# GpSimd makes the low parts of two weight units behind the mixer, instead of the vector engine

## The chip, the cores and the metric

The kernel runs on 1 core of one Trainium2 chip. The metric is the device time of one execution in microseconds (us), as the median of several runs. In the text, DVE is the vector engine, ACT is ScalarE, POOL is GpSimd, PE is TensorE and SP is the queue that issues the weight loads.

## The reference, cut to what matters

One step of a decoder trunk of two layers, on 256 prompt rows and 8 sample rows of width 1024, in float32. Each layer has three parts, and each part ends in a layer norm over the residual:

```python
x = layer_norm(ALPHA * x + 0.5 * (1.0 + g1)[:, None] * swiglu(h, ffn1_wgu, ffn1_wdown), ln_g[0], ln_b[0])
h = modulate(x, s2, sc2)
proj = jnp.einsum('bld,de->ble', h, w_in)
...
mix = jnp.einsum('ble,ed->bld', jnp.concatenate([y_pool, y_lru], axis=-1), w_out)
x = layer_norm(ALPHA * x + (1.0 + g2)[:, None] * mix, ln_g[1], ln_b[1])
h = modulate(x, s3, sc3)
x = layer_norm(ALPHA * x + 0.5 * (1.0 + g3)[:, None] * swiglu(h, ffn2_wgu, ffn2_wdown), ln_g[2], ln_b[2])
```

The middle part is the mixer: a product with `w_in`, a pooling branch and a recurrent branch, and a product with `w_out`.

## The kernel before

**Products.** Every float32 product is made of three TensorE passes: the weight and the activation are each split into a high part (`w_hi`, `m_hi`) and a low part (`w_lo`, `m_lo`), and `product` (L480) sums high by high, low by high and high by low in a PSUM bank. The activations lie transposed: 128 features of a tile on the partitions, and 264 columns (256 prompt rows and 8 samples).

**Units.** The weights come in units of up to 128 x 2048 elements, 78 units a layer, numbered through by g: 21 of the first `w_gu`, 12 of `w_down`, 6 of `w_in`, 6 of `w_out` (39 to 44 in the first layer), 21 of the second `w_gu` (45 to 65) and 12 of `w_down`. A unit passes through three slots of `raw`, `w_hi` and `w_lo`, slot g modulo 3. SyncE loads it into `raw` (`load_unit`, L300) once the low part of unit g - 3 is made. ScalarE copies it into `w_hi` (`split`, L787 and L794) once it has landed and unit g - 3 has been multiplied. The vector engine subtracts `raw` - `w_hi` into `w_lo` (`split`, L993 and L998), which increments the semaphore `lo_split`. `ready(eng, g)` (L292) waits until `lo_split` has counted unit g; the count stands for the unit's number, so low parts have to be made in the order of g. TensorE waits with it before a unit's products.

**The order** on every engine is written by hand. The end of the mixer is the place of the change, in `mixer` of the vector engine (L1251). There `residual` (L1058) makes each of the eight tiles of z out of a PSUM bank, with three instructions: L1062 multiplies the sample columns with the gate, from PSUM into the small tile `stmp`; L1063 makes the prompt columns, from PSUM, a gate and the tile of x; L1067 adds the samples' x to `stmp`. Tiles 0 and 1 come first, then the first sum `zsum` (L1375), and then the low part of the first `w_gu` unit (`split(g0 + 6)`, unit 45 in the first layer, 123 in the second). Then come tiles 2 to 7, of which 2 to 4 are added to `zsum` (L1387). TensorE makes the mean out of `zsum` and tiles 5 to 7 with a matrix of 1/1024 (L492), and after it turns rows of the states for the outputs (`turn_rows`, L688). The vector engine subtracts the mean from z (L1391, the centring), makes the coefficients of the next modulation (L1025 to L1027), and then the low part of the second `w_gu` unit (`split(g0 + 7)`, unit 46 or 124).

ScalarE has meanwhile its own order: the high parts of both units, a table load (L927), the four squares of the centred z (L807), the state rows (L933) and, when TensorE has summed the squares into the variance (L492 from `sq`), the root (L935). The vector engine's `normalise` (L1079) begins with the reciprocal of the root (L1085) and ends in the inputs of the next up phase. Behind it the vector engine makes the low part of unit 47 (L998).

**GpSimd** has few instructions: memsets and loads at the start, and `finish_x` (L420), which makes the new x out of z with two instructions a tile (L428, L430). Behind the mixer it waits in `finish_x(l, 1)` for the reciprocal and for the low part of unit 47 (`ready(pool, ...)`, L425).

Of the kernel before, what the change touches and what calls it, by code (L numbers as in the profile page):

```python
# [7 lines left out]
F32 = mybir.dt.float32  # L8
# [4 lines left out]
SLOTS = 3  # L13
# [22 lines left out]
def trunk(nc: bass.Bass, x_prompt, x_sample, state_pool, state_conv, state_rglru, c_prompt, c_sample,  # L36
# [23 lines left out]
    UNITS = 2 * (UP_UNITS + DOWN_UNITS) + IN_UNITS + OUT_UNITS  # L60
    UP = (0, UP_UNITS + DOWN_UNITS + IN_UNITS + OUT_UNITS)
# [6 lines left out]
    def width(g):  # L68

        u = g % UNITS  # L70
        if OUT <= u < UP[1]:
            return 4 * OUT_PLAN[u - OUT][1] * P
        if DOWN[0] <= u < IN or u >= DOWN[1]:
            return 14 * P
        return 16 * P
# [28 lines left out]
    with ExitStack() as ctx:  # L104
        def sb(name, shape, dt=F32, c=ctx):
            return c.enter_context(nc.sbuf_tensor(name, shape, dt))

        def sem(name):
            return ctx.enter_context(nc.semaphore(name))

        raw = sb("raw", [P, SLOTS, 16 * P])
        w_hi = sb("w_hi", [P, SLOTS, 16 * P], F32R)
        w_lo = sb("w_lo", [P, SLOTS, 16 * P], F32R)
# [79 lines left out]
        def ln_g_of(l, i):  # L193
            return pT[:, l, (NMOD + i) * DT:(NMOD + i + 1) * DT]
# [22 lines left out]
        lo_split = sem("lo_split")  # L217
# [7 lines left out]
        hi_split = sem("hi_split")  # L225
# [66 lines left out]
        def ready(eng, g):  # L292

            eng.wait_ge(lo_split, g + 1)
# [66 lines left out]
        @block.gpsimd  # L361
        def _(pool):
            pool.memset(ident[:], 0.0).then_inc(consts, 1)
            pool.memset(mean_w[:], 1.0 / D).then_inc(consts, 1)
            pool.memset(shift_w[:], 1.0 / (4 * P)).then_inc(consts, 1)
            pool.memset(cT[:], 0.0).then_inc(consts, 1)
            pool.memset(eps[:], EPS).then_inc(consts, 1)
            pool.memset(wg[:], 0.0).then_inc(consts, 1)

            for g, w in enumerate(WINDOWS):  # L370
                pool.memset(inv_head[:, g, w - 1:16], 1.0 / w).then_inc(consts, 1)
                for t in range(w - 1):
                    pool.memset(inv_head[:, g, t:t + 1], 1.0 / (t + 1)).then_inc(consts, 1)
            n = 6 + WT + sum(w - 1 for w in WINDOWS)
            pool.wait_ge(consts, n)
            pool.affine_select(out=ident[:], in_=ident[:], compare_op=ALU.not_equal, fill=1.0, base=0,
                               pattern=[[-1, P]], channel_multiplier=1).then_inc(consts, 1)

            def load(l, dst, src):
                pool.dma_start(dst, src).then_inc(param_landed[l], 16)  # L380

            lw = lambda a, l: a[l].rearrange("(r c) -> r c", c=P)
            nb, nl = NMOD * DT, 3 * DT

            def load_bias(l):
                for dst, src in ((p_rows[l][0:nb, :], lw(b_ada, l)),
                                 (p_rows[l][nb:nb + nl, :], ln_g[l].rearrange("i (r c) -> (i r) c", c=P)),
                                 (p_rows[l][nb + nl:nb + 2 * nl, :], ln_b[l].rearrange("i (r c) -> (i r) c", c=P))):
                    pool.dma_start(dst, src).then_inc(bias_landed, 16)

            def load_rows(l):
                load(l, q_rows[l][0:WT, :], lw(pool_scale, l))
                load(l, q_rows[l][WT:5 * WT, :], conv_w[l].rearrange("k (r c) -> (k r) c", c=P))
                for i, a in ((5, conv_b), (6, b_rg_a), (7, b_rg_x), (8, lru_lambda)):
                    load(l, q_rows[l][i * WT:(i + 1) * WT, :], lw(a, l))
                load(l, st_rows[l][0:B * BUF, :], state_pool[l].rearrange("b t d -> (b t) d"))
                load(l, r_rows[l][0:B * (CW - 1), :], state_conv[l].rearrange("b t d -> (b t) d"))
                load(l, r_rows[l][24:24 + B, :], state_rglru[l])

            def load_heads(l):  # L400
                pool.dma_start(wp[:], w_pool[l].rearrange("g c d -> c g d")).then_inc(heads_landed, 16)
                for k, a in enumerate((w_rg_a, w_rg_x)):
                    for e in range(2):
                        heads = a[l].rearrange("(m e) i j -> e i m j", e=2)[e]
                        pool.dma_start(wg[HD * e:HD * (e + 1), k, :, HD * e:HD * (e + 1)], heads)\
                            .then_inc(heads_landed, 16)

            load_bias(0)

            ready(pool, 1)  # L410
            load_rows(0)
            load_bias(1)
            load_rows(1)
            ready(pool, 5)
            load_heads(0)
            for l in range(DEPTH):
                pool.dma_start(pool_sample[l, :, 0:BUF - 1], state_pool[l, :, 1:BUF]).then_inc(stored, 16)
                pool.dma_start(conv_sample[l, :, 0:CW - 2], state_conv[l, :, 1:CW - 1]).then_inc(stored, 16)

            def finish_x(l, i):  # L420

                n = l * 3 + i
                pool.wait_ge(rstd_ready, n + 1)

                ready(pool, l * UNITS + (IN, UP[1], UNITS)[i] + 2)  # L425
                for m in range(DT):
                    pool.wait_ge(less_mean, n * DT + m + 1)
                    pool.tensor_tensor(x[:, m], z[:, m], rstd[:], ALU.mult).then_inc(x_scaled, 1)  # L428
                    pool.wait_ge(x_scaled, n * DT + m + 1)
                    pool.tensor_scalar(x[:, m], x[:, m], ln_g_of(l, i)[:, m:m + 1], ln_b_of(l, i)[:, m:m + 1],  # L430
                                       ALU.mult, ALU.add).then_inc(x_ready, 1)

            for l in range(DEPTH):
                finish_x(l, 0)
                if l + 1 < DEPTH:
                    pool.wait_ge(gate_mm, 2 * WT)
                    pool.wait_ge(pool_mm, WT)
                    load_heads(l + 1)
                finish_x(l, 1)
                pool.wait_ge(rows_ready, l + 1)  # L440
                a = BUF + B
                for dst, lo, hi in ((pool_prompt[l, 0], 32 - a, 32 - B), (pool_sample[l, :, BUF - 1], 32 - B, 32),
                                    (conv_prompt[l, 0], 64 - B - (CW - 1), 64 - B),
                                    (conv_sample[l, :, CW - 2], 64 - B, 64),
                                    (h_prompt[l], 96 - B - 1, 96 - B), (h_sample[l], 96 - B, 96)):
                    pool.dma_start(dst, s_rows[lo:hi, :]).then_inc(rows_stored, 16)
                if l + 1 < DEPTH:
                    finish_x(l, 2)

            pool.wait_ge(stored, DEPTH * 2 * 16)  # L450
            pool.wait_ge(rows_stored, DEPTH * 6 * 16)
# [528 lines left out]
        def _(dve):  # L980
# [12 lines left out]
            def split(g):  # L993
                if g >= ALL_UNITS:
                    return
                n = width(g)
                dve.wait_ge(hi_split, g + 1)
                dve.tensor_tensor(w_lo[:, g % SLOTS, 0:n], raw[:, g % SLOTS, 0:n],  # L998
                                  w_hi[:, g % SLOTS, 0:n].bitcast(F32), ALU.subtract).then_inc(lo_split, 1)
# [251 lines left out]
            def mixer(l, vector):  # L1251
# [65 lines left out]
                g0 = l * UNITS + IN  # L1317
# [17 lines left out]
                g0 = l * UNITS + OUT  # L1335
# [37 lines left out]
                n = l * 3 + 1  # L1373
                dve.wait_ge(evicted, n * DT + 2)
                own.did(dve.tensor_tensor(zsum[:], z[:, 0], z[:, 1], ALU.add))  # L1375
                split(g0 + 6)
                for m in (2, 3, 4, 5, 6, 7):
                    if m in (4, 7):
                        dve.wait_ge(units_done, g0 + (5 if m == 4 else 6))
# [11 lines left out]
                    dve.tensor_tensor(z[:, a:a + 2], z[:, a:a + 2], wide(bank[MEAN][:, 0:T], 2), ALU.subtract)\  # L1391
                       .then_inc(less_mean, 2)
                coefficients(l, 2)
                split(g0 + 7)
                dve.wait_ge(less_mean, (n + 1) * DT)

            dve.wait_ge(bias_out, 1)
# [13 lines left out]
            for l in range(DEPTH):  # L1411
                down_phase(l, 0)
                variance(l, 0)
                normalise(l, 0, (2, 4, 6))
                split(l * UNITS + IN + 2)
                mixer(l, l * NMOD + S3)
                normalise(l, 1, ())
                split(l * UNITS + UP[1] + 2)
                up_phase(l, 1)
                down_phase(l, 1)  # L1420
                variance(l, 2)
                if l + 1 < DEPTH:
                    normalise(l, 2, (2, 4, 6))
                    split((l + 1) * UNITS + 2)
                    up_phase(l + 1, 0)

            n = STATS - 1
# [46 lines left out]
```

## Time and profile before

| | us |
|---|---|
| median of 3 runs | 1042.57 |
| lowest and highest run | 1042.31, 1042.83 |
| the profiled execution | 1043.05 |
| its span, first to last instruction | 1041.0 |
| TensorE busy | 998.0 |
| vector engine busy | 620.6 |
| ScalarE busy | 453.7 |
| GpSimd busy | 110.6 |

The profile shows one execution. Busy times are the union of an engine's instructions. All times of rows are microseconds from the start of the span. A row of a timeline gives the start, the duration, the engine, the line, the operation, the tile that is written and those that are read, the shapes, how many instructions are merged into the row and, in brackets, how long the engine was idle before it and what ended that. The first layer's end of the mixer lies at 323 to 345 us, the second layer's at 816 to 838 us.

### The profile page before, as it was taken

Reading aid. Unit: us, or ns where it says so; the run is one execution under the profiler, and the core shown is the slowest. Engines: PE = TensorE matmul, PEld = TensorE weight load, DVE = VectorE, ACT = ScalarE, POOL = GpSimd, SP = SyncE. Lnnn points to the kernel's source line nnn. Section 1 sums busy time; section 2 is a strip of 40 time slices with the busy share of each in tenths; the row PEclk is TensorE's granted clock in tenths of the full one; section 3 lists DMA queues with packets and bytes.
Section 4 is the critical chain, followed back from the end, with each engine's and each line's share of the span. In section 5 each row is a group of like instructions: output and inputs, shape, how many; then the busy total and the mean of one; then the engine's idle time right before and its main releaser. Section 6 shows DMA issues by size and latency. Waiting matters only on the chain. (4 is left out here: it accounts for less than half of the span.)

```text
span 1041.0 us, 19646 instructions
## 1 busy us (share of the span) xinstructions
PE 998.0 (96%) x8532; PEld 941.3 (90%) x8532; DVE 620.6 (60%) x930; ACT 453.7 (44%) x548; POOL 110.6 (11%) x171
## 2 busy tenths in 40 slices
PE   4799999999999999999999999999999899999996
PEld 2599999998988899999989999999898889999995
DVE  1366454556898665454567645455689866555464
ACT  2254344334484554443345434433438454444332
POOL 1410000000510330000005000000060042000000
PEclk9799999999999999999999999999999999999998
DMA  9998877876548796867677796858462957664521
GB/s 301 303 312 237 263 222 283 319 251 231 222 134 294 224 301 186 272 220 277 209 208 234 215 308 184 303 180 306 162 235 100 306 148 219 182 192 159 181 86 42
DMA packets 266936, 234.60 MB, mean 225 GB/s; under 512 B 7327, under 2 KB 249113, under 8 KB 266834
## 3 DMA queue, kind: packets, MB, share of 16 engines
q1 hardware_dynamic: 264752, 229.70, 70.0%
q0 software_dynamic: 1792, 2.54, 0.9%
q8 instruction: 67, 1.10, 0.4%
q10 hardware_dynamic: 306, 1.12, 0.3%
q14 instruction: 19, 0.16, 0.0%
HBM read 232.06 MB, written 1.78 MB: 225 GB/s over the span
## 5 line engine op out<-in xcount | busy, mean ns | idle before, releaser
L481 PE MATMUL bank<-m_hi,w_hi 128*128 128x264 f32 x1664 | 477.7, 287 | 12.0 <-DVE m_lo L1106 6.1
L482 PE MATMUL bank<-m_lo,w_hi 128*128 128x264 f32 x1664 | 472.9, 284 | 0.0
L483 PE MATMUL bank<-m_hi,w_lo 128*128 128x264 f32 x1664 | 472.4, 284 | 0.0
L998 DVE TENSOR_TENSOR w_lo<-raw,w_hi 128x2048 fp32r<-128x2048 f32 (+2 forms) x156 | 339.5, 2176 | 204.2 <-ACT w_hi L794 203.6
L794 ACT ACTIVATE w_hi<-raw 128x2048 fp32r<-128x2048 f32 (+2 forms) x156 | 280.0, 1796 | 185.5 <-PE bank L483 158.6
L481 PEld LDWEIGHTS bank<-m_hi,w_hi 128*128 128x128 f32 x1664 | 314.5, 189 | 20.7 <-issue 13.3
L482 PEld LDWEIGHTS bank<-m_lo,w_hi 128*128 128x128 f32 x1664 | 314.8, 189 | 0.1
L483 PEld LDWEIGHTS bank<-m_hi,w_lo 128*128 128x128 f32 x1664 | 313.4, 188 | 0.0
L481 PE MATMUL bank<-h_hi,w_hi 128*128 128x264 f32 x672 | 193.7, 288 | 0.0
L483 PE MATMUL bank<-h_hi,w_lo 128*128 128x264 f32 x672 | 191.0, 284 | 0.0
L482 PE MATMUL bank<-h_lo,w_hi 128*128 128x264 f32 x672 | 190.8, 284 | 0.0
L850 ACT ACTIVATE h_hi<-h_full 128x264 fp32r<-128x264 f32 x84 | 35.7, 425 | 230.9 <-DVE h_full L1184 230.9
L481 PEld LDWEIGHTS bank<-h_hi,w_hi 128*128 128x128 f32 x672 | 126.4, 188 | 3.5 <-issue 3.3
L482 PEld LDWEIGHTS bank<-h_lo,w_hi 128*128 128x128 f32 x672 | 126.6, 188 | 0.2
L483 PEld LDWEIGHTS bank<-h_hi,w_lo 128*128 128x128 f32 x672 | 126.3, 188 | 0.0
L428 POOL TENSOR_TENSOR x<-z,rstd 128x264 f32<-128x264 f32 x40 | 37.3, 933 | 677.0 <-DVE w_lo L998 677.0
L1184 DVE TENSOR_TENSOR h_full<-gate_act,bank 128x264 f32<-128x264 f32 x84 | 35.9, 427 | 75.7 <-PE bank L483 75.7
L1187 DVE TENSOR_TENSOR h_lo<-h_full,h_hi 128x264 fp32r<-128x264 f32 x84 | 37.5, 446 | 41.3 <-ACT h_hi L850 41.3
L508 PE MATMUL bank<-ada_raw,cT 128*32 128x256 f32 x1024 | 60.4, 381 | 0.0
L848 ACT ACTIVATE gate_act<-bank 128x264 f32<-128x264 f32 x84 | 32.3, 385 | 46.9 <-PE bank L483 46.9
L508 PEld LDWEIGHTS bank<-ada_raw,cT 128*32 128x32 f32 x1024 | 30.7, 110 | 22.8 <-issue 2.8
L430 POOL TENSOR_SCALAR x<-x,pT 128x264 f32<-128x264 f32 x40 | 44.0, 1100 | 4.2
(207 smaller groups left out, 539.2 us busy)
## 6 DMA issues: line engine op xcount, KB each, us to landing
raw<-in_ffn_wgu_dram SPq DMA_DIRECT2D x168, 512.0 KB, 5.2
ada_raw<-in_w_ada_dram SPq DMA_DIRECT2D x72, 1024.0 KB, 9.2
raw<-in_ffn_wdown_dram SPq DMA_DIRECT2D x48, 512.0 KB, 3.6
raw<-in_ffn_wdown_dram SPq DMA_DIRECT2D x48, 384.0 KB, 4.3
raw<-in_w_in_dram SPq DMA_DIRECT2D x24, 512.0 KB, 4.5
raw<-in_w_out_dram SPq DMA_DIRECT2D x16, 384.0 KB, 5.4
raw<-in_w_out_dram SPq DMA_DIRECT2D x8, 256.0 KB, 6.8
x_rows<-in_x_prompt_dram ACTq DMA_DIRECT2D x1, 1024.0 KB
```

The source lines that it names most:

```text
L428: pool.tensor_tensor(x[:, m], z[:, m], rstd[:], ALU.mult).then_inc(x_scaled, 1)
L430: pool.tensor_scalar(x[:, m], x[:, m], ln_g_of(l, i)[:, m:m + 1], ln_b_of(l, i)[:, m:m + 1], ALU.mult, ALU.add).then_inc(x_ready, 1)
L481: pe.matmul(out, hi, r_hi, start=start, stop=False)
L482: pe.matmul(out, hi, r_lo, start=False, stop=False)
L483: mm = pe.matmul(out, lo, r_hi, start=False, stop=stop)
L508: mm = pe.matmul(b[32 * g:32 * g + 32, 0:SLICE], cT[:, k, :], ada_raw[:, c, first:first + SLICE], start=k == 0, stop=k == DT - 1, tile_pos ...
L794: act.activation(w_hi[:, g % SLOTS, 0:n], raw[:, g % SLOTS, 0:n], ACT.Copy).then_inc(hi_split, 1)
L848: act.activation(gate_act[:], bank[2 * (n % 3)][:, 0:T], ACT.Silu).then_inc(gate_read, 1)
L850: act.activation(h_hi[:, n], h_full[:], ACT.Copy).then_inc(h_hi_done, 1)
L998: dve.tensor_tensor(w_lo[:, g % SLOTS, 0:n], raw[:, g % SLOTS, 0:n], w_hi[:, g % SLOTS, 0:n].bitcast(F32), ALU.subtract).then_inc(lo_split, 1)
L1184: dve.tensor_tensor(h_full[:], gate_act[:], bank[2 * (n % 3) + 1][:, 0:T], ALU.mult)\
L1187: dve.tensor_tensor(h_lo[:, n], h_full[:], h_hi[:, n].bitcast(F32), ALU.subtract)\
```

## The change

In both layers the two low parts `split(g0 + 6)` and `split(g0 + 7)` leave the vector engine's `mixer`. GpSimd makes them, with the same subtraction of 128 x 2048 elements, in a new function `low_part`: it waits for the high part (`hi_split`) and for the low part of the unit ahead (`ready(pool, g - 1)`). They stand ahead of `finish_x(l, 1)`, and in the first layer behind the loads of the next layer's head weights. The vector engine waits for both, in a `ready` ahead of the low part of the third unit (47 or 125), so that `lo_split` keeps counting in order.

```diff
+            def low_part(g):
+
+                n = width(g)
+                pool.wait_ge(hi_split, g + 1)
+                ready(pool, g - 1)
+                pool.tensor_tensor(w_lo[:, g % SLOTS, 0:n], raw[:, g % SLOTS, 0:n],
+                                   w_hi[:, g % SLOTS, 0:n].bitcast(F32), ALU.subtract).then_inc(lo_split, 1)
+
             for l in range(DEPTH):
                 finish_x(l, 0)
                 if l + 1 < DEPTH:
                     pool.wait_ge(gate_mm, 2 * WT)
                     pool.wait_ge(pool_mm, WT)
                     load_heads(l + 1)
+                for g in (l * UNITS + UP[1], l * UNITS + UP[1] + 1):
+                    low_part(g)
                 finish_x(l, 1)
...
                 own.did(dve.tensor_tensor(zsum[:], z[:, 0], z[:, 1], ALU.add))
-                split(g0 + 6)
                 for m in (2, 3, 4, 5, 6, 7):
...
                 coefficients(l, 2)
-                split(g0 + 7)
                 dve.wait_ge(less_mean, (n + 1) * DT)
...
                 normalise(l, 1, ())
+                ready(dve, l * UNITS + UP[1] + 1)
                 split(l * UNITS + UP[1] + 2)
```

The vector engine at the end of the first layer's mixer, before: the first sum, the low part of the first unit, and the residual of tile 2 (in brackets the semaphores that the instruction waits for).

```order
L1375 TENSOR_TENSOR zsum<-z 128x264 [waits evicted]
L998 TENSOR_TENSOR w_lo<-raw,w_hi 128x2048 [waits hi_split]
L1062 TENSOR_TENSOR stmp<-bank2,mod 128x8 [waits vector_steps,tile_done]
L1063 SCALAR_TENSOR_TENSOR z<-bank2,mod,x 128x256
L1067 TENSOR_TENSOR z<-stmp,x 128x8 [waits vector_steps]
```

The same place on the vector engine now; the lines have moved by 10 (L1067 is L1077).

```order
L1385 TENSOR_TENSOR zsum<-z 128x264 [waits evicted]
L1072 TENSOR_TENSOR stmp<-bank2,mod 128x8 [waits vector_steps,tile_done]
L1073 SCALAR_TENSOR_TENSOR z<-bank2,mod,x 128x256
L1077 TENSOR_TENSOR z<-stmp,x 128x8 [waits vector_steps]
L1396 TENSOR_TENSOR zsum<-zsum,z 128x264 [waits vector_steps,evicted]
```

The residual of tile 2 has moved up to the first sum. GpSimd, first layer, before: the loads of head weights for the next layer (`wp`, `wg`), and the new x.

```order
L401 DMA wp<-in_w_pool_dram 128x4x128 [waits pool_mm,gate_mm]
L405 DMA wg<-in_w_rg_a_dram 64x4x64 x2
L405 DMA wg<-in_w_rg_x_dram 64x4x64 x2
L428 TENSOR_TENSOR x<-z,rstd 128x264 [waits less_mean,lo_split,rstd_ready]
L430 TENSOR_SCALAR x<-x,pT 128x264 [waits x_scaled]
```

The same place on GpSimd now.

```order
L401 DMA wp<-in_w_pool_dram 128x4x128 [waits pool_mm,gate_mm]
L405 DMA wg<-in_w_rg_a_dram 64x4x64 x2
L405 DMA wg<-in_w_rg_x_dram 64x4x64 x2
L438 TENSOR_TENSOR w_lo<-raw,w_hi 128x2048 [waits lo_split,hi_split] x2
L428 TENSOR_TENSOR x<-z,rstd 128x264 [waits less_mean,lo_split,rstd_ready]
```

The two subtractions stand between the loads and the new x. On SyncE nothing has moved.

## Rows read from the trace of the kernel before

**Rows 1.** The page's first part: busy us (share of the span) xinstructions of each engine.

```profile
PE 998.0 (96%) x8532; PEld 941.3 (90%) x8532; DVE 620.6 (60%) x930; ACT 453.7 (44%) x548; POOL 110.6 (11%) x171
```

**Rows 2.** Timeline of the vector engine, first layer, end of the mixer.

```profile
324.75 0.43 DVE L1375 TENSOR_TENSOR zsum<-z 128x264 f32<-128x264 f32 x1
325.24 2.29 DVE L998 TENSOR_TENSOR w_lo<-raw,w_hi 128x2048 fp32r<-128x2048 f32 x1
...
328.04 0.17 DVE L1067 TENSOR_TENSOR z<-stmp,x 128x8 f32<-128x8 f32 x1
...
333.37 0.17 DVE L1067 TENSOR_TENSOR z<-stmp,x 128x8 f32<-128x8 f32 x1
334.40 2.55 DVE L1391 TENSOR_TENSOR z<-z,bank 128x528 f32<-128x528 f32 x4 [0.86 <-PE bank L492]
...
337.42 2.28 DVE L998 TENSOR_TENSOR w_lo<-raw,w_hi 128x2048 fp32r<-128x2048 f32 x1
341.82 1.80 DVE L1085 RECIPROCAL rstd<-rstd 128x264 f32<-128x264 f32 x1 [2.12 <-ACT rstd L935]
```

**Rows 3.** Timeline of ScalarE, the same place.

```profile
323.29 1.92 ACT L794 ACTIVATE w_hi<-raw 128x2048 fp32r<-128x2048 f32 x1 [1.71 <-DMA raw<-in_ffn_wgu_dram]
333.36 1.91 ACT L794 ACTIVATE w_hi<-raw 128x2048 fp32r<-128x2048 f32 x1 [8.15 <-DMA raw<-in_ffn_wgu_dram]
335.29 1.28 ACT L927 ACT_TABLE_LOAD   x1
...
336.69 2.23 ACT L807 ACTIVATE sq<-z 128x528 f32<-128x528 f32 x4
```

**Rows 4.** Timeline of TensorE, the same place: last transposes, sums of squares.

```profile
335.52 0.71 PE L688 MATMUL bank<-ident,hs 128*32 128x128 f32 x5
337.37 3.83 PE L492 MATMUL bank<-sq,mean_w 128*128 128x264 f32 x16 [1.15 <-ACT sq L807]
```

**Rows 5.** Timelines of the three engines, second layer, the same place.

```profile
821.68 0.17 DVE L1067 TENSOR_TENSOR z<-stmp,x 128x8 f32<-128x8 f32 x1
...
827.02 0.17 DVE L1067 TENSOR_TENSOR z<-stmp,x 128x8 f32<-128x8 f32 x1
816.94 1.92 ACT L794 ACTIVATE w_hi<-raw 128x2048 fp32r<-128x2048 f32 x1 [2.07 <-DMA raw<-in_ffn_wgu_dram]
826.74 1.91 ACT L794 ACTIVATE w_hi<-raw 128x2048 fp32r<-128x2048 f32 x1 [7.89 <-DMA raw<-in_ffn_wgu_dram]
829.17 0.71 PE L688 MATMUL bank<-ident,hs 128*32 128x128 f32 x5
830.75 3.83 PE L492 MATMUL bank<-sq,mean_w 128*128 128x264 f32 x16 [0.88 <-ACT sq L807]
```

**Rows 6.** Timelines of the vector engine and GpSimd behind that, first layer.

```profile
351.46 2.29 DVE L998 TENSOR_TENSOR w_lo<-raw,w_hi 128x2048 fp32r<-128x2048 f32 x1
356.95 0.43 DVE L1184 TENSOR_TENSOR h_full<-gate_act,bank 128x264 f32<-128x264 f32 x1 [3.21 <-PE bank L483]
...
359.68 2.83 DVE L998 TENSOR_TENSOR w_lo<-raw,w_hi 128x2048 fp32r<-128x2048 f32 x1 [1.32 <-ACT w_hi L794]
353.88 0.75 POOL L428 TENSOR_TENSOR x<-z,rstd 128x264 f32<-128x264 f32 x1 [46.91 <-DVE w_lo L998]
...
356.66 0.75 POOL L428 TENSOR_TENSOR x<-z,rstd 128x264 f32<-128x264 f32 x1
...
359.61 0.75 POOL L428 TENSOR_TENSOR x<-z,rstd 128x264 f32<-128x264 f32 x1
```

**Rows 7.** Timeline of GpSimd at the start: its smallest and its widest memset.

```profile
1.42 0.09 POOL L367 MEMSET eps<- 128x1 f32 x1
1.46 0.94 POOL L368 MEMSET wg<- 128x1024 f32 x1
```

**Rows 8.** Timeline of SyncE: issue of the load that waits for unit 46's low part.

```profile
340.18 1.74 SPq L308 DMA_DIRECT2D raw<-in_ffn_wgu_dram  x1
```

**Rows 9.** Windows: stretch, busy us (count) of PE, PEld, DVE, ACT, POOL; PEclk, DMA, GB/s.

```profile
20.00:30.00 10.00, 5.77 (x56) 3.13 (x52) 4.24 (x9) 3.59 (x6) 0.00 (x0) 0.77 1.14 328
```

## The prediction

> **What bounds the kernel now.** I read the page's first part first: TensorE is busy for 998.0 of the span's 1041.0 us, the vector engine for 620.6, GpSimd for 110.6 [rows 1]. So vector work costs time only where TensorE waits for it. The change touches one such place in each layer: the layer norm behind the mixer, where TensorE has no unit to multiply. I read that place in the order of time, engine by engine, in the timelines of the first layer, and then the same rows of the second.
>
> The vector engine [rows 2]: behind the first sum (324.75) it makes the low part of unit 45 (325.24, 2.29 us), then six residuals, whose last write begins at 333.37; the mean is subtracted from 334.40; coefficients follow, the low part of unit 46 (337.42, 2.28), and then 2.12 us of idling until ScalarE's root. ScalarE [rows 3]: the high part of unit 46 cannot begin before 333.36, because its weights land only then (8.15 us of idling for a DMA). Behind it stand a table load (335.29) and the four squares (from 336.69). TensorE [rows 4]: its transposes of the state rows end at 335.52 + 0.71 = 336.23; then it idles 1.15 us for the first square, and sums the squares from 337.37. From there the chain is variance, root, reciprocal, inputs of the next phase. The second layer is the same with other slack [rows 5]: TensorE idles 0.88 us for the square.
>
> So the path runs through landing, high part, table load and square, not through the vector engine. It has 1.15 us to spare in layer 0 and 0.88 in layer 1 before it sets the end; and both low parts are inside that.
>
> **The change, part by part.** *Removed from the vector engine:* two instructions of 2.29 and 2.28 us in each layer [rows 2]. What is this worth? The second stands before 2.12 us of idling and gives nothing. The first would end the residuals earlier, but the first square waits for the table load that ends at 335.29 + 1.28 = 336.57, whose start hangs on a landing [rows 3]; the load of that unit is issued long before, in an order that the change leaves. A gain is therefore excluded as far as these rows go: at best 0.
>
> *Added to GpSimd:* two subtractions of 2048 columns in each layer. The trace shows none that wide there. The nearest row is the 264-column one, 0.75 us [rows 6]. GpSimd's one-column memset takes 0.09 and its 1024-column one 0.94 [rows 7]. Upper end: a fixed part of only 0.09 gives 0.09 + 2048 x 0.66/264 = 5.21 us. Lower end: a memset, with one stream, costs 0.85/1023 = 0.83 ns a column; two reads cost at least 1.66, which leaves 0.31 fixed and gives 0.31 + 3.40 = 3.71. The two ends are equally far from what the rows fix, so I take their middle, 4.5 us, and keep both ends.
>
> The Trainium skill (GPSIMD Engine Reference, section Performance versus the Vector engine) gives 4497 ns for a two-input fp32 operation of 2048 columns; by it the sum would be the one below. No row of this trace shows that price.
>
> *What the new instruction holds up.* While GpSimd reads, some vector instructions stand still. A vector subtraction with both inputs in SBUF, issued at 359.68 while GpSimd's 359.61 one ran until 360.36, took 2.83 us instead of 2.29 [rows 2, 6]: it ran as if begun at 360.22, 0.14 before GpSimd's end. A vector product with one input in PSUM (356.95, 0.43 us) ran through a GpSimd one that lasted from 356.66 to 357.41 without any loss [rows 6].
>
> The Trainium skill (SBUF — State Buffer, section Who interferes with whom) has this as an exclusive lock: the first of the two keeps the shared port for the whole instruction, and the other blocks fully. The trace agrees with its 0.54 us of standing still. By the lock the result is the sum below; were the port only shared, each residual would be slowed a little and the sum would be about 0.
>
> Each residual has three instructions: L1062 and L1063 read PSUM and one SBUF tile and run on; L1067 reads two SBUF tiles (`stmp`, `x`) and stands still. So the vector engine gets as far as the L1067 of tile 2 and stops there until GpSimd is through.
>
> *Layer 0.* The high part of unit 45 ends at 323.29 + 1.92 = 325.21 [rows 3]. GpSimd starts 353.88 - (351.46 + 2.29) = 0.13 us behind what it waits for [rows 6]: 325.34, end 329.84. L1067 of tile 2 runs as if begun at 329.70; before, it began at 328.04 [rows 2]: 1.66 us late, though 2.29 us of work are gone. The rest of the residuals keeps its pace (5.33 us between the two L1067), for TensorE's tiles are done by then; the last L1067 begins at 335.03. Mean and transposes move by 1.66, the spare 1.15 is used up, and the sums of squares start 1.66 - 1.15 = **0.51 us** late.
>
> *Layer 1.* 816.94 + 1.92 + 0.13 = 818.99 start, 823.49 end, L1067 at 823.35 instead of 821.68, 1.67 late; less the 0.88 of slack [rows 5]: **0.79 us**.
>
> *The second new instruction* starts at 333.36 + 1.91 + 0.13 = 335.40 in layer 0 and at 826.74 + 1.91 + 0.13 = 828.78 in layer 1 [rows 3, 5]. It must come behind the last L1067, which begins at 335.03 and at 827.02 + 1.67 = 828.69: 0.37 and only 0.09 us ahead. Then it runs beside the mean's subtractions, which read PSUM. The three coefficient instructions behind them read SBUF twice: they could begin at 334.40 + 2.55 + 1.66 = 338.6 and wait until 339.8, then need about 0.5. The reciprocal begins behind the root, at 341.82 and later, so this costs nothing; without that cover it would cost the 1.2 us of the wait.
>
> *The rest at nothing.* The vector engine's new wait for the low part of unit 46 stands behind the normalising, just ahead of the low part at 351.46 [rows 6], when GpSimd has been done for 11 us; only that low part is queued behind it. TensorE needs both units only behind the reciprocal of 341.82. The load that waits for unit 46's low part is issued at 340.18 [rows 8], and that part is ready at 339.9 where it was 339.70. GpSimd's own next work (the new x) waits for unit 47's low part anyway.
>
> **Sum**: 0.51 + 0.79 = 1.30 us. The profiled execution took 1043.05 us in all (its span 1041.0 and 2.05 around it), so 1044.35 by it; it stands 0.48 above the median of the runs, 1042.57, from which I forecast 1043.9.
>
> **The rivals.**
>
> *The second new instruction overtakes the last residual write.* It decides from a duration of 4.5 + 0.09 = 4.59 us in layer 1 and 4.5 + 0.37 = 4.87 in layer 0, or from weights that land that much earlier. For it: the margin in layer 1 is an eighth of the 0.75 us between the middle and either end of the bounds. Against it: the forecast order holds up to 4.59. If it does in layer 1 alone, the last L1067 runs as if begun at 828.78 + 4.5 - 0.14 = 833.14 instead of 827.02: 6.12 - 0.88 = 5.24 late. With layer 0's 0.51 this is 5.75, or 1048.3; at 4.7 us each it is 1048.7. TensorE would then stand almost still for six us. In the stretch 20 to 30, where it was busy for 5.77 of 10 us, the granted clock averaged 0.77 between its levels of 1.2 and 2.4 GHz [rows 9]: a loss of up to 2.3 us on top. In both layers, at 5.0 us: 5.74 + 5.74 = 11.5, or 1054.1; at the upper end 11.9.
>
> *Nothing stands still*, because only long vector instructions are held, or the change doesn't do what it says. For it: no row shows an 8-column instruction beside GpSimd. Then the residuals end early, the table load still decides, and the time is 1042.6.
>
> *A gain*: an earlier mean would have to bring an earlier square. Against it is the landing at 333.36. At most the 1.15 and 0.88 us that TensorE idles for the square: 1040.5.
>
> **How the numbers follow.** Forecast 0.49; overtaking in layer 1 alone 0.26; in both 0.11; nothing stands still 0.10; a gain 0.04. The forecast's own range, 4.3 to 4.59 us each, is 1043.5 to 1044.1. From 1042.3 to 1049.0 the range holds the forecast, the case of no stall and overtaking in one layer without most of the clock's loss, about 0.8. About 0.2% (2.1 us) is what a measurement of this kernel can tell from no change: 1.30 lies inside it. So same is 0.49 + 0.10 = 0.59, slower 0.37, faster 0.04.
>
> **What would show it.** The new instruction's row: about 4.5 us, starting 0.13 behind the high part. The L1067 of tile 2 should be a row of some 4 us instead of 0.17. The first square's sum on TensorE should start behind the transposes without idling, 0.5 and 0.8 us late. If the last L1067 is a row of over 4 us, the rival has come; if all L1067 stay at 0.17, nothing stood still. A duration far from 4.5 would make the forecast wrong first.

## The result, and the profile after

The change made the kernel slower: the ratio of the time after to the time before is 1.0055, with a 95% interval of 1.0040 to 1.0071. Times the 1042.57 us shown at the start, this is 1048.3 us. The median of the 13 runs of the changed kernel was 1049.48 us, and they lay between 1043.88 and 1057.50; the 13 runs of the kernel before beside them lay between 1041.54 and 1045.56, with a median of 1042.86. So the change did two things: it moved the time, and it spread it. Six of the 13 took at most 1047.38 and average 2.7 us over the mean of the runs before; the other seven, from 1049.48, average 8.8. The 1048.3 lies between the two groups.

The profiled execution of the changed kernel took 1045.26 us (span 1043.4), 2.2 more than the one before. The first part of its page answers to [rows 1]:

```profile
PE 999.0 (96%) x8532; PEld 942.4 (90%) x8532; DVE 620.8 (59%) x926; ACT 453.9 (44%) x548; POOL 128.6 (12%) x175
```

GpSimd has four instructions more and 18.0 us more of work. The vector engine has four fewer, and its rows are as long in all as before: what it lost in work it stands still inside held instructions. Its timeline at the end of the mixer, first layer (start, duration, engine, line, operation, tiles), answers to [rows 2]:

```profile
324.30 0.43 DVE L1385 TENSOR_TENSOR zsum<-z 128x264 f32<-128x264 f32 x1
325.44 4.04 DVE L1077 TENSOR_TENSOR z<-stmp,x 128x8 f32<-128x8 f32 x1
...
334.64 0.17 DVE L1077 TENSOR_TENSOR z<-stmp,x 128x8 f32<-128x8 f32 x1
335.67 2.55 DVE L1400 TENSOR_TENSOR z<-z,bank 128x528 f32<-128x528 f32 x4 [0.86 <-PE bank L502]
338.13 1.61 DVE L1035 TENSOR_TENSOR coef<-mod,pT 128x72 f32<-128x72 f32 x1
341.87 1.80 DVE L1095 RECIPROCAL rstd<-rstd 128x264 f32<-128x264 f32 x1 [1.72 <-ACT rstd L945]
```

in the second layer, the same addition of tile 2:

```profile
819.22 4.10 DVE L1077 TENSOR_TENSOR z<-stmp,x 128x8 f32<-128x8 f32 x1
```

and GpSimd's, first and second layer:

```profile
324.85 4.59 POOL L438 TENSOR_TENSOR w_lo<-raw,w_hi 128x2048 fp32r<-128x2048 f32 x1 [18.32 <-ACT w_hi L804]
335.10 4.55 POOL L438 TENSOR_TENSOR w_lo<-raw,w_hi 128x2048 fp32r<-128x2048 f32 x1 [5.66 <-ACT w_hi L804]
...
828.75 4.53 POOL L438 TENSOR_TENSOR w_lo<-raw,w_hi 128x2048 fp32r<-128x2048 f32 x1 [5.45 <-ACT w_hi L804]
```

An 8-column addition that takes 0.17 us takes 4.04, beside a GpSimd instruction that runs until 329.44. The last one takes 0.17 again: it begins 0.46 us ahead of the second GpSimd instruction. The coefficient (L1035) stands still too, at no cost: the reciprocal still waits 1.72 us for the root.

ScalarE's and TensorE's rows of the changed kernel answer to [rows 3 to 5]; first layer, then the second:

```profile
322.85 1.92 ACT L804 ACTIVATE w_hi<-raw 128x2048 fp32r<-128x2048 f32 x1 [1.72 <-DMA raw<-in_ffn_wgu_dram]
333.11 1.91 ACT L804 ACTIVATE w_hi<-raw 128x2048 fp32r<-128x2048 f32 x1 [8.35 <-DMA raw<-in_ffn_wgu_dram]
...
333.52 0.71 PE L502 MATMUL bank<-zsum,mean_w 128*128 128x264 f32 x2 [2.27 <-DVE z L1077]
334.07 1.51 PE L502 MATMUL bank<-z,mean_w 128*128 128x264 f32 x6
336.79 0.71 PE L698 MATMUL bank<-ident,hs 128*32 128x128 f32 x5
337.43 3.83 PE L502 MATMUL bank<-sq,mean_w 128*128 128x264 f32 x16
```

```profile
816.71 1.92 ACT L804 ACTIVATE w_hi<-raw 128x2048 fp32r<-128x2048 f32 x1 [1.78 <-DMA raw<-in_ffn_wgu_dram]
...
827.37 1.25 PE L502 MATMUL bank<-zsum,mean_w 128*128 128x264 f32 x2 [2.34 <-DVE z L1077]
828.42 2.53 PE L502 MATMUL bank<-z,mean_w 128*128 128x264 f32 x6
832.80 3.83 PE L502 MATMUL bank<-sq,mean_w 128*128 128x264 f32 x16
```

I measure both layers from the end of the first unit's high part to the first sum of squares, since all that stands between them is the place of the change. Before, that was 337.37 - 325.21 = 12.16 us and 830.75 - 818.86 = 11.89 [rows 3 to 5]. After, it is 337.43 - 324.77 = 12.66 and 832.80 - 818.63 = 14.17. Layer 0 loses **0.50 us**, as forecast (0.51). Layer 1 loses **2.28**, not 0.79. The same eight products of the mean, which took 0.71 and 1.51 in layer 0, took 1.25 and 2.53 in layer 1. Windows of six us over that stretch (busy us of PE, PEld, DVE, ACT and POOL with counts; granted clock, DMA share, GB/s), the kernel before and the changed one:

```profile
826.00:832.00 6.00, 5.12 (x38) 4.06 (x39) 5.04 (x13) 5.23 (x7) 0.00 (x0) 1.00 1.07 371
```

```profile
826.00:832.00 6.00, 4.63 (x24) 3.65 (x26) 3.39 (x12) 3.62 (x4) 3.25 (x1) 0.72 1.07 372
```

The granted clock was full before and 0.72 in the mean after: (1 - 0.72) x 6 / 0.5 = 3.4 us at 1.2 GHz instead of 2.4. Ahead of it TensorE had idled 2.34 us for the late residuals; in the kernel before it idled 0.92 there:

```profile
825.89 0.71 PE L492 MATMUL bank<-zsum,mean_w 128*128 128x264 f32 x2 [0.92 <-DVE z L1067]
```

### The profile page after: what moved, and what is told of

It reads as the page before. It is cut to its first block and busy times, and to the rows that moved or that the text cites. A ratio compares the mean times of both kernels' runs of the same rounds, so it can differ in the third digit from the quotient of the medians.

```text
span 1043.4 us, 19652 instructions
## 1 busy us (share of the span) xinstructions
PE 999.0 (96%) x8532; PEld 942.4 (90%) x8532; DVE 620.8 (59%) x926; ACT 453.9 (44%) x548; POOL 128.6 (12%) x175
## 5 line engine op out<-in xcount | busy, mean ns | idle before, releaser
L1008 DVE TENSOR_TENSOR w_lo<-raw,w_hi 128x2048 fp32r<-128x2048 f32 (+3 forms) x152 | 330.1, 2172 | 204.1 <-ACT w_hi L804 203.6
```

## Experiments

Expectations stand as written before each run. Ratios are to the kernel before on the same chip.

**The change itself again.** The changed kernel three times more, unaltered.

> The changed kernel once more, for its spread and for a profile of a slower execution. Theory (the second GpSimd subtraction sometimes overtakes the last residual write, L1077): the times fall apart into about 1044 to 1046 us without overtaking and about 1048 to 1058 with it in one or both layers; a profile above 1048 shows an L1077 row of over 4 us as the last residual write. Rival (the scatter comes from elsewhere, such as later landings): a slow profile shows the last L1077 at 0.17 us and the extra time outside the stretch behind the mixer.

> The changed kernel once more, for one profile of whichever course it takes. Theory (overtaking): if the execution is above 1048 us, one L1077 behind tile 2 is a row of some 4 us and TensorE's clock falls behind the mixer; if it is below, all but that of tile 2 are at 0.17 us and the clock falls in the second layer alone. Rival (later landings): an execution above 1048 us with every other L1077 at 0.17 us.

> The changed kernel a last time, for its spread against the line of the gated form (1044.1 us at a mean clock of 0.990, 1045.6 at 0.988, 1046.9 at 0.986, 1047.9 at 0.984), and for one more profile. Theory (two losses on top of the 1.3 us: the clock's, which the mean clock of an execution tells, and overtaking, which comes on top of it): most executions lie within 0.7 us of the gated line, and those with an overtaken write lie 4 to 5 us above it for one layer and 9 to 10 for two. Rival (the clock alone makes the slow executions): all of them lie on the line.

The ratios were 1.0025 (1.0012 to 1.0037; 12 runs from 1044.06 to 1052.34) and 1.0059 (1.0029 to 1.0089; 9 runs from 1043.67 to 1057.52); the middle one is a single execution of 1046.99. In all four profiles layer 0 is 0.50 longer and the clock fell in layer 1 alone. In the single one it stayed low there for twice as long, 6.8 us; its windows:

```profile
826.00:832.00 6.00, 4.30 (x11) 2.94 (x12) 3.03 (x13) 3.40 (x3) 3.15 (x1) 0.59 1.06 373
832.00:840.00 8.00, 8.00 (x71) 6.05 (x73) 3.78 (x8) 4.57 (x7) 1.38 (x1) 0.88 1.20 290
```

Layer 1 was then 15.57 us long, 3.7 more than before. And its last residual began only 0.03 us ahead of GpSimd's second instruction:

```profile
828.82 0.17 DVE L1077 TENSOR_TENSOR z<-stmp,x 128x8 f32<-128x8 f32 x1
828.85 4.52 POOL L438 TENSOR_TENSOR w_lo<-raw,w_hi 128x2048 fp32r<-128x2048 f32 x1 [5.22 <-ACT w_hi L804]
```

Over the four profiles this margin is 0.18 to 0.46 us in layer 0 and 0.03 to 0.32 in layer 1. It goes with the landing of the second unit: where that unit's high part begins 8.34 us behind the end of the first one's (333.11 - 324.77), the margin is 0.46, and where it begins 7.91 behind, 0.03. In layer 1 of the kernel before it began 826.74 - 818.86 = 7.88 us behind [rows 5], which by the same reckoning leaves no margin. None of the four shows the order turned round, and none was of an execution above 1048 us.

**One unit at a time.** `first_only` leaves the first unit on GpSimd and gives the second back to the vector engine, behind the coefficients; `second_only` gives back the first.

```diff
-                for g in (l * UNITS + UP[1], l * UNITS + UP[1] + 1):
-                    low_part(g)
+                low_part(l * UNITS + UP[1])
...
+                ready(dve, g0 + 6)
+                split(g0 + 7)
...
-                ready(dve, l * UNITS + UP[1] + 1)
```

```diff
-                for g in (l * UNITS + UP[1], l * UNITS + UP[1] + 1):
-                    low_part(g)
+                low_part(l * UNITS + UP[1] + 1)
...
+                split(g0 + 6)
```

> Only the first unit's low part is on GpSimd; the second stays with the vector engine behind the coefficients. Theory: the stall at tile 2 remains and nothing can overtake, so 1.3 us over the kernel before, up to 1.5 us a layer more where TensorE's clock falls to its lower level in the longer gap: 1.001 to 1.004 of before, with a spread of under 3 us. Rival (the second subtraction does not matter): as slow and as scattered as the whole change, 1.0055.

> Only the second unit's low part is on GpSimd; the vector engine makes the first among its residuals as before. Theory: the second starts behind the last residual write (335.4 against 333.5 us in the first layer), holds up only the coefficients, which have 2 us of idling behind them, and gives 0: 0.999 to 1.001 of before. Rival (any wide subtraction on GpSimd costs): about half of the whole change, 1.003.

The first unit alone: 1.0013 (1.0005 to 1.0022), 11 runs from 1043.54 to 1046.82, none of them far out. Its profile has the 0.50 of layer 0 and the low clock in layer 1. The second alone: 0.9996 (0.9988 to 1.0005). There GpSimd starts well behind the last residual, and only the coefficient stands still:

```profile
332.87 0.17 DVE L1076 TENSOR_TENSOR z<-stmp,x 128x8 f32<-128x8 f32 x1
336.36 2.97 DVE L1034 TENSOR_TENSOR coef<-mod,pT 128x72 f32<-128x72 f32 x1
341.17 1.80 DVE L1094 RECIPROCAL rstd<-rstd 128x264 f32<-128x264 f32 x1 [1.42 <-ACT rstd L944]
334.70 4.54 POOL L438 TENSOR_TENSOR w_lo<-raw,w_hi 128x2048 fp32r<-128x2048 f32 x1 [28.40 <-ACT w_hi L803]
```

So the steady loss is the first unit's, and a held instruction costs nothing where a later wait covers it. Executions of over 1048 us came only with both units on GpSimd; but on the chip of these two runs the whole change had just one in 12, so their absence here says little.

**The order held, and the order broken.** `gated` makes GpSimd wait for the last residual; `forced` delays the last residual by three memsets of 0.28 us, so that GpSimd's second instruction comes first.

```diff
+                low_part(l * UNITS + UP[1])
+                pool.wait_ge(evicted, (l * 3 + 2) * DT)
+                low_part(l * UNITS + UP[1] + 1)
```

```diff
+                    if m == 7:
+                        own.did(dve.memset(gate_act[:], 0.0))
+                        own.did(dve.memset(h_full[:], 0.0))
+                        own.did(dve.memset(rstd[:], 0.0))
                     residual([(m, m)], G2, x, evicted)
```

> The whole change, but GpSimd waits for all eight residuals before it begins the second subtraction, so that it cannot overtake. Theory: as with the first unit alone, 1.001 to 1.004 of before, spread under 3 us, every L1077 but that of tile 2 at 0.17 us. Rival (overtaking is not the cause of the scatter): 1.0055 and times up to 1057 us as in the whole change.

> The whole change with three small memsets (of tiles that are idle there) ahead of the last residual, some 0.7 us, so that the second GpSimd subtraction is always first. Theory (overtaking makes the slow executions): the last L1077 is a row of some 4 us in both layers, the sums of the squares start 5.4 us late in each, and TensorE's clock falls in the gap: 10.9 us over before and up to 2.3 us a layer on top, 1.010 to 1.015, near the slowest executions of the whole change. Rival (the slow executions have another cause): 0.7 us a layer more than the whole change, under 1.008, and the last L1077 stays at 0.17 us.

Held: 1.0025 (1.0015 to 1.0035), 12 runs from 1044.03 to 1047.89, and nothing above. On the same chip the change itself had 1.0025 too, with one of 12 above, so these runs alone don't show that the wait removed anything. The profile of `gated` does show a place where it was needed, in the second layer:

```profile
828.82 1.91 ACT L805 ACTIVATE w_hi<-raw 128x2048 fp32r<-128x2048 f32 x1 [7.74 <-DMA raw<-in_ffn_wgu_dram]
830.95 0.17 DVE L1078 TENSOR_TENSOR z<-stmp,x 128x8 f32<-128x8 f32 x1
831.20 4.54 POOL L438 TENSOR_TENSOR w_lo<-raw,w_hi 128x2048 fp32r<-128x2048 f32 x1 [5.44 <-DVE z L1078]
```

The second unit's high part ended at 830.73. In the changed kernel GpSimd starts 0.08 us behind that (335.10 behind 333.11 + 1.91), which here would be 830.81, ahead of the last residual at 830.95. GpSimd waited for the residual instead (L1078), until 831.20.

Broken: 1.0144 (1.0129 to 1.0160), four runs within 0.3 us of 1058.6. In its profile the last residual has the long row:

```profile
335.95 4.50 POOL L438 TENSOR_TENSOR w_lo<-raw,w_hi 128x2048 fp32r<-128x2048 f32 x1 [5.35 <-ACT w_hi L804]
...
336.76 3.71 DVE L1077 TENSOR_TENSOR z<-stmp,x 128x8 f32<-128x8 f32 x1
340.52 1.25 PE L502 MATMUL bank<-z,mean_w 128*128 128x264 f32 x2 [4.25 <-DVE z L1077]
```

The last residual ran as if begun 0.15 us ahead of GpSimd's end (336.76 + 3.71 - 0.17 = 340.30; GpSimd ends at 340.45). TensorE idled 4.25 us in layer 0 and 4.29 in layer 1, and the clock fell behind both:

```profile
340.00:348.00 8.00, 7.48 (x35) 5.49 (x36) 3.54 (x8) 3.08 (x5) 0.45 (x1) 0.58 1.15 280
838.00:846.00 8.00, 4.22 (x27) 3.04 (x28) 6.57 (x8) 2.77 (x6) 3.71 (x1) 0.79 1.17 299
```

By the measure of the first section the layers are 7.2 and 6.8 us longer than before, 14.0 of the 15.1 us.

What this says of the scatter rests mostly on the times. Of the 35 executions of the change, 24 took at most 1047.73 us, and none of the 12 of `gated` took over 1047.89; 11 took 1049.48 to 1057.52. Against the mean granted clock of an execution, `gated` runs along a line: 1044.0 at 0.990, 1045.6 at 0.988, 1046.9 at 0.986, 1047.9 at 0.984 (some at 0.995 and above, at 1045.9 to 1047.8, lie beside it). Of the 11, six are well above that line at their own clock: three by 4.5 to 5.4 us (1050.76, 1052.34, 1052.78) and three by about 8 to 10 (1056.74, 1057.50, 1057.52). One layer overtaken, or both, fits these two groups: three of the four runs of `forced`, at mean clocks of 0.981 and 0.982, lie 9 to 10 above the line continued (the fourth, at 0.989, does not fit it). The rows of `gated` above show that landings do come early enough to turn the order. But no profile caught such an execution in the unforced kernel, so that these six were overtaken is inferred, not shown. The other five, all among the first 13 runs, lie 1.5 to 2.5 us above the line, or off it (1052.06 at 0.992), and no run explains them.

**The clock alone.** `gated_fill` is `gated` with four products that nobody needs, ahead of the mean, which fill TensorE's idling.

```diff
+                pe.wait_ge(evicted, n * DT + 1)
+                for _ in range(4):
+                    stat(bank[0], mean_w, z[:, 0], True, True)
                 pe.wait_ge(evicted, n * DT + 6)
                 stat(bank[MEAN], mean_w, zsum[:], True, False)
```

> The gated form (no overtaking) with four unused matrix sums on TensorE in its gap of 2.3 us ahead of the mean, about 1.9 us of work, to keep it busy. Theory (a part of the loss is TensorE's clock, which falls for 3.4 us in the second layer because of that gap): the granted clock stays at the upper level behind the mixer in both layers, the three sums of the mean take 1.5 us and not 2.5, and the time is 1.3 us over before, 1.0013. Rival (the slow sums of the mean have another cause): as gated, 1.0025, or slower by the added work.

The ratio was 1.0013 (1.0004 to 1.0021). Second layer of its profile, the first high part, TensorE and the window:

```profile
817.19 1.92 ACT L808 ACTIVATE w_hi<-raw 128x2048 fp32r<-128x2048 f32 x1 [1.68 <-DMA raw<-in_ffn_wgu_dram]
...
827.86 0.71 PE L503 MATMUL bank<-zsum,mean_w 128*128 128x264 f32 x2 [0.46 <-DVE z L1081]
828.41 1.51 PE L503 MATMUL bank<-z,mean_w 128*128 128x264 f32 x6
831.77 3.83 PE L503 MATMUL bank<-sq,mean_w 128*128 128x264 f32 x16
826.00:832.00 6.00, 5.54 (x40) 4.17 (x39) 4.87 (x16) 4.27 (x5) 2.26 (x1) 1.00 1.05 382
```

The idle time ahead of the mean is 0.46 us, the clock stays full, and layer 1 is 831.77 - 819.11 = 12.66 long: 0.77 more than before, where 0.79 was forecast. Layer 0 has 0.52. Both together are 1.29 us, and 0.13% of the 1043.5 that the kernel before took here is 1.36. This kernel is what I had forecast. In the profile of `gated`, with the low clock, layer 1 is 14.27 long: the clock costs 1.61 us there. The ratios of the two kernels, 1.0025 and 1.0013, differ by 1.25 us, but their intervals overlap; the size rests on the rows of one profile each.

**Does one long instruction hold, or GpSimd's work as such?** `pieces` makes each low part with eight instructions of 256 columns.

```diff
+                for c in range(0, n, 2 * P):
+                    o = pool.tensor_tensor(w_lo[:, g % SLOTS, c:c + 2 * P], raw[:, g % SLOTS, c:c + 2 * P],
+                                           w_hi[:, g % SLOTS, c:c + 2 * P].bitcast(F32), ALU.subtract)
```

> The whole change with each GpSimd subtraction cut into eight of 256 columns. Theory (the vector engine is held for the whole GpSimd instruction): no L1077 row above 0.9 us, each of the residuals' two-input instructions waits for at most one piece of 0.75 us; nine of them at some 0.4 us each are 3.6 us, less the 2.3 us that are gone, so about 0.2 to 1 us a layer over before, 1.000 to 1.002, without the long tail. Rival (the hold is not bound to one instruction): the L1077 of tile 2 still waits until all eight are through, some 5 us, and the time is that of the whole change or more.

The ratio was 0.9995 (0.9986 to 1.0003). GpSimd needs 5.98 us for a unit instead of 4.59, and the vector engine goes on between the pieces:

```profile
325.25 5.98 POOL L440 TENSOR_TENSOR w_lo<-raw,w_hi 128x256 fp32r<-128x256 f32 x8 [18.34 <-ACT w_hi L809]
...
325.82 0.19 DVE L1082 TENSOR_TENSOR z<-stmp,x 128x8 f32<-128x8 f32 x1
326.05 0.92 DVE L1401 TENSOR_TENSOR zsum<-zsum,z 128x264 f32<-128x264 f32 x1
327.67 0.62 DVE L1082 TENSOR_TENSOR z<-stmp,x 128x8 f32<-128x8 f32 x1
```

No instruction waits longer than the rest of a piece (0.62 for 0.17, 0.92 for 0.43). The loss is gone, and no gain has come. That is not yet a test of a freed vector engine, for its waits for pieces use up what it saves:

```profile
323.25 1.92 ACT L809 ACTIVATE w_hi<-raw 128x2048 fp32r<-128x2048 f32 x1 [1.73 <-DMA raw<-in_ffn_wgu_dram]
333.56 0.17 DVE L1082 TENSOR_TENSOR z<-stmp,x 128x8 f32<-128x8 f32 x1
```

The last residual begins 333.56 - 325.17 = 8.39 us behind the end of the first high part, and began 333.37 - 325.21 = 8.16 behind it before [rows 2, 3]. The sums of squares come 0.16 us later in layer 0 and 0.02 earlier in layer 1, less than the 0.2 to 1 us that was expected.

**Where the path does run.** If landing, high part, table load and square set the time, an earlier table load must bring a gain in the kernel before. `table_early` moves it ahead of the second high part, into ScalarE's 8 us of waiting for the landing. `early_high` makes in addition the first inputs of the next phase (`high`, L823) ahead of the high part of unit 47 (the last three lines of the diff).

```diff
                 for i in range(2, OUT_UNITS):
+                    if i == 5:
+                        act.activation(spare[:], eps[:], ACT.Sqrt)
                     split(g0 + i + 2)
-                act.activation(spare[:], eps[:], ACT.Sqrt)
...
+                high(l, 2)
                 split(l * UNITS + UP[1] + 2)
-                high(l, 2)
```

> The kernel before, with ScalarE's table load moved ahead of the second unit's high part, into the idling for its landing. GpSimd is as before. Theory of the prediction (the path behind the mixer runs through landing, high part, table load and first square, and TensorE's idling of 1.15 and 0.88 us hangs on it): the first square begins 1.3 us earlier, TensorE's idling ahead of the sums of squares goes, 2.0 us less, 0.9981. Rival (the vector engine sets that place): no change, 1.000.

> The kernel before with ScalarE's table load moved ahead as in the run before this (table_early), and with the high part of the third unit (47) moved behind the high parts of the normalised input, which had waited for that unit's landing. Theory (the 1.2 and 0.95 us that the early table load gave were lost again at that landing): 2.0 us less than before, 0.998. Rival (they were lost elsewhere): no change, 1.000.

> The same two moves on ScalarE, on the change with GpSimd's subtractions cut into eight pieces. Theory (in pieces the low parts on GpSimd neither cost nor give anything at this place): as early_high, 0.998 to 0.999. Rival (with ScalarE's wait gone the vector engine's freed 4.6 us show): 0.997 or less.

The table load alone: 0.9998 (0.9990 to 1.0007). The sums of squares do start 1.2 us earlier in layer 0 (10.95 behind the first high part, not 12.16), with the residuals where they were: so it was ScalarE's order, and not the vector engine, that held the squares up in the kernel before. But ScalarE then waits for another landing, unit 47's, ahead of the phase's first inputs:

```profile
336.75 3.83 PE L492 MATMUL bank<-sq,mean_w 128*128 128x264 f32 x16
...
342.73 1.91 ACT L794 ACTIVATE w_hi<-raw 128x2048 fp32r<-128x2048 f32 x1 [1.63 <-DMA raw<-in_ffn_wgu_dram]
344.54 0.49 ACT L823 ACTIVATE m_hi<-sq,coef 128x256 fp32r<-128x256 f32 x1
345.90 0.36 PE L481 MATMUL bank<-m_hi,w_hi 128*128 128x264 f32 x1 [1.74 <-DVE m_lo L1107]
```

With both moves the ratio is **0.9976** (0.9967 to 0.9985; 10 runs, median 1041.29): faster than both kernels of this case.

```profile
324.87 1.92 ACT L794 ACTIVATE w_hi<-raw 128x2048 fp32r<-128x2048 f32 x1 [1.69 <-DMA raw<-in_ffn_wgu_dram]
...
344.55 0.51 ACT L823 ACTIVATE m_hi<-sq,coef 128x256 fp32r<-128x256 f32 x1 [2.46 <-DVE sq L1090]
345.97 0.36 PE L481 MATMUL bank<-m_hi,w_hi 128*128 128x264 f32 x1 [0.81 <-DVE m_lo L1107]
351.30 1.90 ACT L794 ACTIVATE w_hi<-raw 128x2048 fp32r<-128x2048 f32 x1
```

The row of the same first product in the kernel before:

```profile
345.60 0.36 PE L481 MATMUL bank<-m_hi,w_hi 128*128 128x264 f32 x1 [0.81 <-DVE m_lo L1106]
```

The first product comes 19.18 us behind the end of the first high part (326.79), and came 20.39 behind it before: 1.2 us gained in layer 0, and 0.95 in layer 1 (19.18 for 20.13). With the low parts on GpSimd in pieces as well, the ratio is 0.9979 (0.9970 to 0.9988): no further gain. But in pieces the last residual is again 8.39 behind the first high part, against 8.16 in `early_high`, and the sums of squares come 0.23 us later. With both moves TensorE goes from the transposes to the squares without idling, so here the residuals are on the path. What a vector engine that is free and not held would bring there, no run shows.

## Why the prediction was right, and where it was not

- **The price of the new instruction**: forecast 4.5 us, measured 4.52 to 4.61 in the four profiles of the changed kernel. The Trainium skill's 4497 ns (GPSIMD Engine Reference, section Performance versus the Vector engine) agrees within 0.11 us.
- **What is held**: right, down to the row. L1077 of tile 2 took 4.04 and 4.10 us, and the subtractions of the mean, which read PSUM, ran beside GpSimd at their old 2.55. The pace of the residuals behind the held one stayed as forecast. The Trainium skill's exclusive lock (SBUF — State Buffer, section Who interferes with whom) agrees: the length of the hold is that of the one GpSimd instruction, as `pieces` shows.
- **The shift less the slack**: 0.51 and 0.79 forecast; 0.50 to 0.52 in layer 0 of every profile with the first unit on GpSimd in one instruction, `forced` apart, and 0.77 in layer 1 where the clock stayed up. `gated_fill`, with 1.0013, is the forecast's 1.30 us.
- **The likeliest time was too low**: 1043.9 against 1048.3. That lies in the range, but near its end, and the median of the 13 runs, 1049.48, is 0.5 us beyond it; slower came, which had 0.37, and same, which had 0.59, did not. That the range holds the time is in part luck: its upper part was put there for overtaking in one layer, and that the rival's 1048.3 is the measured figure is chance, since none of the 35 executions took between 1047.73 and 1049.48. Two terms are missing from the sum.
  - *The clock*, the step that failed. The prediction priced TensorE's idling for the late mean only within the overtaking rival, and put it at nothing in the sum. But the shift of 1.66 us alone lengthens TensorE's idling ahead of the mean from 0.92 to 2.34 us in layer 1, and in every profile of the changed kernel, of `first_only` and of `gated` the clock fell there; in `gated_fill`, with the gap filled, it did not. Against the 12.66 us of `gated_fill` this cost 1.4 to 1.7 us in three of them, 2.9 in one. With the 1.30 of the sum it makes about the 2.7 us of the six faster ones of the first 13 runs. The length of the gap does not tell when the clock falls: layer 0 kept its full clock behind 2.23 to 2.41 us in all four profiles, layer 1 lost it behind 2.26 to 2.57, and in `forced` layer 1 kept it behind 2.29. Why is open.
  - *The overtaking*, given 0.26 and 0.11. Its margin was forecast at 0.37 and 0.09 us; it is 0.18 to 0.46 and 0.03 to 0.32 from one execution to the next. The prediction treated it as one case out of several, the same in every execution; the times speak for most executions without it and some with it, perhaps six of 35. Its price, 15.1 us for both layers in `forced`, lies between the 11.5 that was forecast without the clock's part and what a loss of up to 2.3 us in each layer makes of it. With five slow executions unexplained, what lifted the other seven of the first 13 runs to 8.8 us over is shown for none of them.
- **No gain from the vector engine's freed 4.6 us**: no gain came, and the reason given for it holds: `table_early` moved the squares with ScalarE's table load alone. `pieces` and `early_high_pieces` don't test it further, since in them the vector engine waits for pieces as long as it saves. The prediction named the limit rightly, but not the one behind it: unit 47's landing.
- **What was costed at nothing** (the coefficients; the second unit, as long as it keeps its place): right; `second_only` is at 0.9996. `first_only` (1.0013) lies below `gated` (1.0025) though both profiles show the low clock; their intervals overlap, and I leave that open.

## What to carry to other kernels

Work given to GpSimd in one long instruction can hold the vector engine's smallest two-input instruction for the whole of its time: look not at the lengths of what runs beside it but at who waits for the first one held, and cut the instruction into pieces where that one is on the path. When a change makes TensorE wait longer in a thin stretch, price the clock along with the wait, and when two engines race for an order with a few tenths of a microsecond between them, ask what the other order would cost, and hold the right one with a semaphore if it is dear. Before freeing an engine, ask which wait ends last: here ScalarE's order was worth 2.5 us, and moving the vector engine's two low parts brought nothing in any form.

## What the runs showed of the hardware

- The hold works in both directions: a 256-column GpSimd piece took 0.73 us, and 0.93 where a vector addition of two SBUF tiles came between.
- Cutting has its price: eight pieces took 5.98 us beside the residuals and 5.54 to 5.60 in the second unit, one instruction 4.59.
- The granted clock fell behind 2.26 to 2.57 us of TensorE's idling in the second layer and stayed full behind 2.23 to 2.41 us in the first, in all four profiles of the changed kernel; low stretches of 3.4 us cost 1.4 to 1.7 us there, one of twice the length 2.9.
